# Prompt attention in pairs of heads: scores on row halves two units ahead, values on column halves

**Profile.** One profiled execution on the slowest core, in us unless ns is written; L12 is line 12 of the kernel. 1 busy time (PEld: TensorE's weight loads), 2 busy tenths in 40 slices (PEclk: granted clock), 3 DMA queues, 4 the chain that ended last, 5 costly groups with the idle time before them and its releaser, 6 DMA issues.

```text
span 1861.4 us, 26641 instructions
## 1 busy us (share of the span) xinstructions
PE 1665.3 (89%) x11052; PEld 1368.4 (74%) x11052; DVE 686.8 (37%) x1261; ACT 283.8 (15%) x552; POOL 87.8 (5%) x160
## 2 busy tenths in 40 slices
PE   4997999987969988899888899679999899999995
PEld 3886998865638966576566788557887788888884
DVE  3364453363580023232322100210112755665343
ACT  1421111123100022322231001000000100000000
POOL 0000000000000200000000232310000000000000
PEclk9998999988977777888898877689999999999997
DMA  4211101112004650111010566342222223222321
GB/s 175 68 57 48 36 5 49 47 38 82 23 29 167 144 72 29 34 40 34 29 40 17 159 204 204 115 118 71 86 73 66 79 80 91 91 90 73 92 87 46
DMA packets 61386, 143.69 MB, mean 77 GB/s; under 512 B 12529, under 2 KB 32050, under 8 KB 59954
## 3 DMA queue, kind: packets, MB, share of 16 engines
q1 hardware_dynamic: 41042, 97.01, 17.1%
q0 software_dynamic: 14464, 42.35, 7.9%
q10 hardware_dynamic: 5760, 2.62, 0.5%
HBM read 134.44 MB, written 11.65 MB: 78 GB/s over the span
## 4 chain that ended last, share of the span: by engine, by line
PE 86%; DVE 8%; ACT 3%; issue 1%; DMA 1%; POOL 0%; DVEq 0%; ACTq 0%; POOLq 0%
PE PS L2234 20%; PE PS L258 18%; PE PS L248 16%; PE PS L1795 4%; PE PS L1536 3%; PE PS L1561 2%; PE PS L1823 2%; PE PS L1881 2%; PE PS L1499 1%; PE PS L1557 1%; ACT arena L1587 1%; PE PS L657 1%; PE PS L669 1%; PE PS L670 1%; PE PS L1552 1%
## 5 line engine op out<-in xcount | busy, mean ns | idle before, releaser
L248 PE MATMUL PS<-xn,ring 128*128 128x260 f32 x1344 | 324.4, 397 | 11.4 <-DVE xn L321 5.8
L248 PEld LDWEIGHTS PS<-xn,ring 128*128 128x128 f32 x1344 | 260.6, 198 | 58.7 <-DVE xn L321 6.6
L2234 PE MATMUL PS<-arena 128*128 128x260 f32 x908 | 206.2, 382 | 0.0
L258 PE MATMUL PS<-xn,ring 128*128 128x260 f32 x864 | 199.0, 393 | 4.9 <-DVE arena L1038 2.5
L258 PEld LDWEIGHTS PS<-xn,ring 128*128 128x128 f32 x864 | 168.5, 196 | 32.8 <-DVE arena L1038 2.9
L2234 PEld LDWEIGHTS PS<-arena 128*128 128x128 f32 x908 | 172.5, 190 | 26.5
L2234 PE MATMUL PS<-arena,ring 128*128 128x260 f32 x700 | 161.2, 387 | 5.2 <-DVE arena L2334 5.2
L2234 PEld LDWEIGHTS PS<-arena,ring 128*128 128x128 f32 x700 | 134.6, 192 | 26.7 <-DVE arena L2334 5.7
L258 PE MATMUL PS<-arena,ring 128*128 128x260 f32 x512 | 124.1, 403 | 2.2 <-DVE arena L2088 1.6
L258 PEld LDWEIGHTS PS<-arena,ring 128*128 128x128 f32 x512 | 103.2, 203 | 19.7 <-DVE arena L2088 2.0
L1536 PE MATMUL PS<-arena 64*128 64x128 f32 (+3 forms) x128 | 56.4, 601 | 34.4 <-ACT arena L1587 33.8
(11 more groups left out here) (471 smaller groups left out, 2104.7 us busy)
## 6 DMA issues: line engine op xcount, KB each, us to landing
ring<-in_w SPq DMA_DIRECT2D x133, 512.0 KB, 3.6
arena<-in_pages SPq DMA_DIRECT2D x64, 192.0 KB, 3.7
arena<-in_pages POOLq DMA_DIRECT2D x64, 192.0 KB, 3.9
ring<-in_w SPq DMA_DIRECT2D x24, 256.0 KB, 2.9
arena<-in_x POOLq DMA_DIRECT2D x2, 2080.0 KB, 8.7
o_winp<-in_win POOLq DMA_DIRECT2D x8, 511.0 KB, 23.6
arena<-in_pages_v SPq DMA_DIRECT2D x48, 64.0 KB, 1.9
arena<-in_pages_v POOLq DMA_DIRECT2D x40, 64.0 KB, 2.2
```

The lines of the kernel that those rows point to most:

```text
L248: ins = nc.tensor.matmul(PS[:, 2 * bank + half, 0:HALF], weight(g, k), XN[:, k, half * HALF:(half + 1) * HALF], start=k == 0, stop=k == KT ...
L258: ins = nc.tensor.matmul(PS[:, 2 * bank + half, 0:HALF], weight(g, k), src[:, k0 + k, half * HALF:(half + 1) * HALF], start=first and k == ...
L2234: ins = nc.tensor.matmul(q_bank(q, j), q_left(q, j, k), q_right(q, j, k), start=first and k == 0, stop=last and k == q_width(q) - 1)
```

**Timings so far.**

- median of 3 runs: 1864.7 us (1862.78 to 1865.06)
- the profiled execution: 1863.33 us
- its span: 1861.4 us
- TensorE busy: 1665.3 us, 89% of the span
- VectorE busy: 686.8 us, 37%
- ScalarE busy: 283.8 us, 15%
- GpSimd busy: 87.8 us, 5%
- mean granted clock of TensorE: 0.901

**Computes.**

```python
h = rmsnorm(x, lp['norm1_g'])
m_qk, m_v, m_o, m_if, a_q, a_kv, a_gate, r_cols, merge = split_last(h @ lp['w_in'], IN_SPLITS)
y_m, m_new = mlstm_mix(m_qk, m_v, m_o, m_if, m_state, ...)     # matrix memory
y_a, nsa_new = nsa_fn(a_q, a_kv, a_gate)                        # sparse attention
y_r, r_new = rwkv_mix(r_cols, r_state, lp)                      # RWKV-7
gates = jax.nn.sigmoid(merge.astype(jnp.float32)).reshape(B, T, 3, D_MODEL)
merged = gates[:, :, 0] * (y_m @ lp['w_branch_m']) + gates[:, :, 1] * (y_a @ lp['w_branch_a']) + ...
```

```python
s = jnp.einsum('bqgjd,bkgd->bgjqk', qg, k) * A_SCALE
p = jax.nn.softmax(jnp.where(mask, s, NEG), axis=-1)
o = jnp.einsum('bgjqk,bkgd->bqgjd', p, v)
...
o = g[:, :, 0] * o_cmp + g[:, :, 1] * o_sel + g[:, :, 2] * o_win
```

**Patch.**

**Attention.** A unit is now a tile, an index `j` and a branch: 32 units of two heads, head `j` of each group. Its two score products use row halves 0 and 1 of TensorE, and write banks 2 * (u % 2) and the next: two pairs of banks, so scores are issued two units ahead. `Pb`, `NBi` and `SUMi` have four buffers of half the size. Transposes are taken by up to two blocks of keys at a time (`GROUPS`), 48 steps in place of 40, each with one copy, all of them on ScalarE. Values are products of 128x64 on column halves, by 128 columns. The compressed scores use a block-diagonal `KC`, four products of 64 columns for all eight heads; they are issued for tile qt + 1 within tile qt, and their transposes come four at a time, with ScalarE's copies. The output copy is one for each tile instead of two. Fill slots are looked up in `SLOT`; they are 48 as before, but none stands ahead of the first wait for compressed probabilities, and in the last tile only the first of a unit's two steps has one. VectorE's chains for a tile's compressed rows are cut in two (`cmp_a` to the subtraction of the maximum, `cmp_b` from the sums on), the maxima of units 0 and 1 between them. The diff is cut; removed lines that the listing above shows are left out.

**Elsewhere.** The products of 64x64 that ran several times on one half alternate halves: in the position sums, `hid`, RWKV's chunks and recurrence, and at L1815 (on column halves). The last level of RWKV's inverse no longer makes the correction of `TTt`; what waited for that addition waits for the one of `Tt`.

```diff
+                            for h in range(2 if l < 4 else 0):
+                                q = slice(64 * h, 64 * h + 64)
                                 ins = nc.tensor.matmul(PS[q, g // 8, g % 8 * 64:g % 8 * 64 + 64], Wt[q, g, :], TTt[q, g, :], start=True, stop=True)
                         ins.then_inc(*step("pe", "t_ps", l, x))
                 pe.wait_ge(*at("tt", 4, 0))
                 product(pe, start["o"] + 3, 2, XN)
-                for x in range(2):
-                    pe.wait_ge(*at("t", 4, x))
+                pe.wait_ge(*at("tt", 4, 1))
...
+                        n = slice(t * 64, t * 64 + 64)
                         for h in range(2):
                             q = slice(64 * h, 64 * h + 64)
...
                             nc.tensor.matmul(PS[q, 0, n], AR[q, t, c, 0, :], S[q, t, :], start=True, stop=False)
+                        for h in range(2):
+                            q = slice(64 * h, 64 * h + 64)
                             ins = nc.tensor.matmul(PS[q, 0, n], MK[q, c, t, 0, :], ROW["v"][q, c, t, :], start=False, stop=True)
...
-                        for name, dst, bank in (("tt", Tt, 4), ("t", TTt, 0)):
+                        for name, dst, bank in (("tt", Tt, 4), ("t", TTt, 0))[:2 if l < 4 else 1]:
...
+        Pb = [take(1024).rearrange("p (g n) -> p g n", g=2) for _ in range(4)]
+        NBi = [take(2) for _ in range(4)]
+        SUMi = [take(2) for _ in range(4)]
...
+        UNITS = [(qt, j, br) for qt in range(4) for j in range(4) for br in range(2)]
+        GROUPS = (((0,),), ((0, 1),), ((0, 1), (2,)), ((0, 1), (2, 3)))
+        KB = [(u, x) for u, (qt, j, br) in enumerate(UNITS) for x in range(len(GROUPS[qt]))]
...
+        SLOTS_ = [("cmp", 0, 0), ("cmp", 0, 1)]
+        for u, (qt, j, br) in enumerate(UNITS):
+            SLOTS_ += [("kb", u, x) for x in range(len(GROUPS[qt])) if qt < 3 or x == 0]
+            if u % 8 == 7 and qt < 3:
+                SLOTS_ += [("cmp", qt + 1, 0), ("cmp", qt + 1, 1)]
+        SLOT = {x: n for n, x in enumerate(SLOTS_)}
...
-                    for g in range(2):
-                        for j in range(2):
-                            for l in range(8):
+                    for j in range(2):
+                        for l in range(8):
+                            for g in range(2):
...
-                    for g in range(2):
-                        q = slice(64 * g, 64 * g + 64)
-                        for j in range(2):
-                            for l in range(16):
+                    for j in range(2):
+                        for l in range(16):
+                            for g in range(2):
+                                q = slice(64 * g, 64 * g + 64)
...
                 def cmp_scores(qt):
+                    for j in range(4):
+                        ins = nc.tensor.matmul(PS[:, 4, j * 64:j * 64 + 64], Q[:, j, qt * 128:(qt + 1) * 128], KC, start=True, stop=True)
+                    ins.then_inc(*step("pe", "cmp_ps", qt))
+                def cmp_rows(qt):
+                    pe.wait_ge(*at("cmp_p", qt))
+                    for x in range(2):
+                        for h in range(4):
+                            ins = nc.tensor.transpose(PS[0:32, 4, h * 128:h * 128 + 128], SCm[:, (4 * x + h) * 32:(4 * x + h) * 32 + 32], id128)
+                        ins.then_inc(*step("pe", "cmp_pt_ps", qt, x))
+                        stall_pe(pe, ("cmp", qt, x))
+                        pe.wait_ge(*at("cmp_pt", qt, x))
+                def scores(u):
+                    qt, j, br = UNITS[u]
+                    W = (qt + 1) * 128
+                    if u >= 2:
+                        pe.wait_ge(*at("exp", u - 2))
                     for g in range(2):
                         q = slice(64 * g, 64 * g + 64)
...
+                        ins = nc.tensor.matmul(PS[:, 2 * (u % 2) + g, 0:W], Q[q, j, qt * 128:W], KV[q, (2, 4)[br], 0:W], start=True, stop=True)
+                    ins.then_inc(*step("pe", "sc_ps", u))
+                cmp_scores(0)
                 scores(0)
...
+                scores(1)
+                cmp_rows(0)
+                for u, (qt, j, br) in enumerate(UNITS):
+                    pe.wait_ge(*at("p", u))
+                    if u + 2 < len(UNITS):
+                        scores(u + 2)
+                    cols = slice(j * 128, (j + 1) * 128)
+                    for x, kbs in enumerate(GROUPS[qt]):
+                        n = KB_AT[(u, x)]
+                        if u % 8 == 5 and x == 0 and qt < 3:
+                            pe.wait_ge(*at("cmp_in", qt + 1))
+                        for i, kb in enumerate(kbs):
+                            for g in range(2):
+                                o = (2 * i + g) * 128
+                                ins = nc.tensor.transpose(PS[:, 4, o:o + 128], Pb[u % 4][:, g, kb * 128:(kb + 1) * 128], id128)
                         ins.then_inc(*step("pe", "pt_ps", n))
...
+                        stall_pe(pe, ("kb", u, x))
+                        if x == 0 and br == 0:
+                            if u % 8 == 0 and qt:
+                                pe.wait_ge(*at("o_out", qt - 1))
+                            for g in range(2):
+                                q = slice(64 * g, 64 * g + 64)
+                                nc.tensor.matmul(PS[q, 5, cols], VC[0:32, q], PTC[0:32, g * 512 + j * 128:g * 512 + j * 128 + 128],
+                                                 start=True, stop=False)
                         pe.wait_ge(*at("pt", n))
...
+                        for i, kb in enumerate(kbs):
+                            for g in range(2):
+                                q = slice(64 * g, 64 * g + 64)
+                                o = (2 * i + g) * 128
+                                ins = nc.tensor.matmul(PS[q, 5, cols], VR2[:, br, kb, q], PTb[n % 2][:, o:o + 128],
+                                                       start=False, stop=br == 1 and kb == qt)
                         ins.then_inc(*step("pe", "pv", n))
+                    if u % 8 == 4 and qt < 3:
+                        cmp_scores(qt + 1)
+                    if u % 8 == 7 and qt < 3:
+                        cmp_rows(qt + 1)
...
+                cmp_exp(0)
+                exp(0)
+                cmp_copies(0)
+                for u, (qt, j, br) in enumerate(UNITS):
+                    if u + 1 < len(UNITS):
+                        exp(u + 1)
+                    if u % 8 == 5 and qt < 3:
+                        cmp_exp(qt + 1)
+                    for x, kbs in enumerate(GROUPS[qt]):
+                        n = KB_AT[(u, x)]
+                        w = 256 * len(kbs)
                         act.wait_ge(*at("pt_ps", n))
...
+                        if n >= 2:
+                            act.wait_ge(*at("pv", n - 2))
+                        nc.scalar.copy(PTb[n % 2][:, 0:w], PS[:, 4, 0:w]).then_inc(*step("act", "pt", n))
+                        stall_act(act, ("kb", u, x))
+                    if u % 8 == 7:
+                        act.wait_ge(*at("pv", KB_AT[(u, len(GROUPS[qt]) - 1)]))
+                        nc.scalar.copy(YA[:, :, qt * 128:(qt + 1) * 128], PS[:, 5, :].rearrange("p (j n) -> p j n", j=4)).then_inc(*step("act", "o_out", qt))
+                        if qt < 3:
+                            cmp_copies(qt + 1)
...
+                cmp_a(0)
+                nb(0)
+                nb(1)
+                cmp_b(0)
+                scale_p(0)
+                for x in range(2):
+                    stall_dve(v, ("cmp", 0, x))
+                for u, (qt, j, br) in enumerate(UNITS):
+                    if u + 1 < len(UNITS):
+                        scale_p(u + 1)
+                    if u + 2 < len(UNITS):
+                        nb(u + 2)
+                    if u % 8 == 5 and qt < 3:
+                        cmp_b(qt + 1)
+                    for x in range(len(GROUPS[qt])):
+                        stall_dve(v, ("kb", u, x))
+                    if u % 8 == 4 and qt < 3:
+                        cmp_a(qt + 1)
```

More of the change, by code:

```diff
@@ L1399, in build @@
         HX, HSG = take(64), take(64)
-        KC = take(32)
+        KC = take(64)
         VC = take(128)
@@ L1438, in stall_act @@
         def stall_act(act, s):
-            u, third = s // 3, s % 3
+            if s not in SLOT:
+                return
+            u, third = SLOT[s] // 3, SLOT[s] % 3
             if third == 1:
@@ L1529, in scores @@
-                def scores(i):
-                    qt, g, br = UNITS[i]
-                    W = (qt + 1) * 128
-                    q = slice(64 * g, 64 * g + 64)
-                    if i >= 1:
-                        pe.wait_ge(*at("exp", i - 1))
-                    for j in range(4):
-                        ins = nc.tensor.matmul(PS[:, j, 0:W], Q[q, j, qt * 128:W], KV[q, (2, 4)[br], 0:W], start=True, stop=True)
-                    ins.then_inc(*step("pe", "sc_ps", i))
-                scores(0)
@@ new lines, in cmp_exp, with cmp_copies @@
```

(25 more changed lines are left out.)

176 lines of the change are left out of this document (53 added, 123 removed).

**Effect.** Faster: a run takes 6.4% less time than it did.

The changed kernel takes 1744.16 us (median of 4 runs, 1740.04 to 1745.23), 0.936 of the time before (95% interval 0.933 to 0.939); 1741 had been forecast. The profiled execution is the fastest of the four, 1740.04 us with a span of 1738.4.

What follows compares the result with a forecast made beforehand. TensorE is the bound, losing time to waits and low clock. 1863.3 profiled less 101 (loop), 17.5 (ahead of it) and 3.7 (RWKV) gives 1741 us; its own range 1715 to 1762, overall 1710 to 1790.

Steps and rivals of the forecast that it cites:

- The sum: Attention loop: 231 us work plus 22, 7.6, 4.8 and 3 added gives 269 against 370, 101 us less.
- sums and hid: Ahead of the loop: position sums and L1499 pair at unchanged clock, to 4.4 and 13.1 us, gaining 17.5.
- the inverse: RWKV: the inverse's last level loses 128 of its 256 records at 29 ns, gaining 3.7 us.
- RWKV's orders: Reordered products of inverse and recurrence already run at 29 ns; with chunk products and L1815 taken as 0, -3 to +2.
- Edges: Attention loop: tiling mode changes cost 0.17 us each, three in each of 32 units, 16 us; 22 with the others.
- Copies in tile 3: The second group of tile 3 has no fill, so its copy is exposed: 8 x 0.95 = 7.6 us.
- The start: Loop start: TensorE waits for compressed probabilities without the fill, 4.8 us idle; low clock then costs about 3 more.
- The clock rival: Rival, attention loop: mean clock stays at 0.86, 38 us more, 1779 us total; chance 17%.
- Column halves: Values and position sums were taken to pair on column halves; rival that they do not: 1766 us, chance 5%.
- That is the buffer: Attention loop: four heads' scores fill banks 0 to 3, so the next unit waits for exponentials, 33.8 us in all.
- a danger to the copies: Tile 0 on ScalarE: copies behind the next exponential, one slot in three ahead of a sigmoid, still leave 0.9 us to spare.
- looking ahead gives nothing: Rival, loop: a copy behind exponential, maximum and score opens each unit's chain, 157 us more, 1898 us; chance 4%.

**Why the prediction was right, and where it was not.**

- **The sum.** The loop was forecast at 269 and took 272.0; sums and hid were to give 17.5 and gave 4.8 + 12.4 (8.70 to 3.90 and 26.30 to 13.86, where 4.4 and 13.1 had been forecast); the inverse was to give 3.7 and gave 3.3 (56.2 to 52.9 by its windows; its last level took 4.1). RWKV's orders, taken at 0, gave 2.3, inside their bounds. The reason given for 0 does not hold: the recurrence starts at 287.8, so it is not among the 1922 records, which end at 280.6. The sums' agreement is in part luck: they were to pair at unchanged clock, but it rose from 0.77 to 1.00 in that stretch. (In the trace they are 128x64 products on column halves, not the 64x64 ones that the text on the kernel before calls them.) The range's listed terms end at 1721, not at 1715. The rest of the 123 us between the two profiled executions, some 2, lies in stretches that the change hardly touches.
- **Edges** at 0.17 each, three a unit: 0.15, 0.20, 0.06 and 0.09 were measured, 0.50 in all, so a unit of tile 0 was to take 4.17 + 0.51 = 4.68 and took 4.67. That price, read from two lone stretches far from the loop, carried best.
- **Copies in tile 3**: eight waits of 0.68, as named; some 0.84 each from the end of the transposes, 0.95 forecast. **The start**: 3.9 idle, 4.8 forecast. Behind it the first transposes took 0.83 instead of 0.43 and the fill 5.03 instead of 3.60, so the low clock cost 1.8 there, where about 3 had been allowed.
- **The clock** rival did not come: 0.98. That the low clock goes with gaps was argued from before; turning ScalarE's order alone (0.97), and turning it back (0.87), shows it for this loop.
- **Column halves** paired: eight value records take 0.59 on both halves and 1.02 on one. The Trainium skill (TensorE: Matmul & The Clock Gate, The mechanism, What overlaps and what doesn't) says that weight loads overlap running products only where the row group differs. These rows disagree: the eight loads (870.69 to 871.11) run beside the eight products, all of them over the same 128 rows.
- **The step that failed is the cause of the waits.** "That is the buffer" is not what the runs show: one pair of banks and one unit ahead do as well within 3 us (1746.4), the order alone takes the waits away with the old banks (33.8 to 3.6), and the new banks with ScalarE's order of before leave TensorE 77 us idle in the loop, 25 of them behind the fill's products. That the forecast came out is in part luck: the change also turned ScalarE's order, which the prediction walked through only as a danger to the copies. Its rival "looking ahead gives nothing" came nearest, in that a chain behind other work eats the gain; in the run that shows this, though, the exponentials stand behind the copies, and not the copies behind the exponentials.

**What to carry to other kernels.**

A wait for an engine's output says who came last, not why. Go to the waited-for instruction, find when its operands were ready, and read what stood ahead of it in its own queue. Where that is a wait for something unrelated, moving a few lines may give what new buffers were meant to give. And a stage's length from first to last record tells a tenth of a per cent that the total can't.

**What was not expected of the hardware.**

Narrow products that keep TensorE busy all the time (hid: 13.86 of 13.86 us, 26.30 before) may still run at the lower clock, and the same products ran at full clock with dense ones of 3.7 us ahead of each 2 us of them. Two or three products of one half in a row, of 64 columns, cost 1.35 us in 86.8 against alternating ones, though a mean of 29 ns a record, taken from the inverse, had led to expect nothing.
